# Five extra 512-column TensorE products per step of a recurrent stage

**Profiler page.** One profiled execution on the slowest core, in us unless ns is written; L12 is line 12 of the kernel. 1 busy time (PEld: TensorE's weight loads), 2 busy tenths in 40 slices (PEclk: granted clock), 3 DMA queues, 4 the chain that ended last, 5 costly groups with the idle time before them and its releaser, 6 DMA issues.

```text
span 2616.1 us, 87990 instructions; the slowest of 8 cores (2606.8 to 2616.1 us)
## 1 busy us (share of the span) xinstructions
PE 1897.6 (73%) x35336; PEld 1301.8 (50%) x35424; DVE 1463.3 (56%) x2969; ACT 1223.1 (47%) x2482; POOL 953.2 (36%) x1361
## 2 busy tenths in 40 slices
PE   1599998577777557777755777775577775999756
PEld 0244443466664246666424666642466663434333
DVE  1576541466664546666454666635466666433565
ACT  2422203466554346655434565543466653344553
POOL 0333311454541335544134554413445443321230
PEclk9899999666568866655886565678655667999878
DMA  9355351010000001000000100000000005330202
GB/s 252 92 147 124 75 148 29 2 30 7 8 5 11 4 2 31 14 8 6 10 4 3 32 13 7 6 10 6 2 9 12 8 6 112 105 49 25 57 25 73
DMA packets 45465, 102.39 MB, mean 39 GB/s; under 512 B 4164, under 2 KB 16964, under 8 KB 43272
## 3 DMA queue, kind: packets, MB, share of 16 engines
q1 hardware_dynamic: 28776, 65.75, 7.9%
q0 software_dynamic: 16288, 31.00, 7.5%
HBM read 106.76 MB, written 20.97 MB: 49 GB/s over the span
## 4 chain that ended last, share of the span: by engine, by line
PE 51%; ACT 14%; issue 14%; DVE 9%; POOL 9%; DMA 2%; ACTq 0%; DVEq 0%; SPq 0%; POOLq 0%
PE ps L296 51%; POOL E L310 6%; ACT E L300 5%; DVE E L310 3%; DMA E<-ada 2%; ACT E L935 2%; POOL G L310 2%; ACT E L931 2%; DVE E L313 1%; DVE G L310 1%; ACT E L946 1%; POOL FT L310 1%; ACT E L947 1%; DVE G L313 1%; DVE T L307 0%
## 5 line engine op out<-in xcount | busy, mean ns | idle before, releaser
L296 PE MATMUL ps<-E 64*64 64x64 bf16 (+1 forms) x22652 | 873.3, 235 | 279.6 <-ACT E L300 122.0
L296 PEld LDWEIGHTS ps<-E 64*64 64x64 bf16 x22652 | 765.3, 142 | 391.3 <-issue 381.3
L300 ACT ACTIVATE E<-ps 128x512 bf16<-128x512 f32 (+2 forms) x1064 | 530.1, 518 | 467.8 <-PE ps L296 451.2
L310 POOL TENSOR_TENSOR E<-G,E 128x256 f32<-128x256 bf16 (+2 forms) x272 | 199.8, 735 | 575.7 <-ACT E L935 485.8
L296 PE MATMUL ps<-G,E 64*64 64x64 bf16 (+1 forms) x3516 | 310.3, 239 | 103.6 <-DVE LB L1128 45.9
L310 DVE TENSOR_TENSOR E<-ps,E 128x256 bf16<-128x256 f32 (+1 forms) x704 | 302.2, 442 | 131.0 <-PE ps L296 115.4
L296 PE MATMUL ps<-HT,E 128*128 128x512 bf16 (+1 forms) x1284 | 286.7, 382 | 27.0 <-ACT E L300 13.4
L310 DVE TENSOR_TENSOR E<-ps,CB 128x512 bf16<-128x512 f32 (+1 forms) x400 | 229.0, 601 | 115.4 <-PE ps L296 114.5
L296 PEld LDWEIGHTS ps<-G,E 64*64 64x64 bf16 (+1 forms) x3516 | 219.4, 135 | 125.2 <-issue 117.2
L296 PE MATMUL ps<-HT,G 128*128 128x512 bf16 x803 | 213.7, 417 | 20.7 <-ACT E L912 17.7
L296 PEld LDWEIGHTS ps<-HT,E 128*128 128x128 bf16 (+1 forms) x1312 | 128.4, 99 | 183.2 <-issue 33.7
(11 more groups left out here) (181 smaller groups left out, 2712.8 us busy)
## 6 DMA issues: line engine op xcount, KB each, us to landing
E<-ada SPq DMA_DIRECT2D x48, 512.0 KB, 6.3
G<-xT SPq DMA_DIRECT2D x8, 1024.0 KB, 22.5
E<-ewt POOLq DMA_DIRECT2D x32, 256.0 KB, 8.9
x<-G SPq DMA_DIRECT2D x32, 256.0 KB, 2.1
G<-ewt POOLq DMA_DIRECT2D x32, 256.0 KB, 3.7
E<-ewout POOLq DMA_DIRECT2D x2, 2048.0 KB, 17.7
o_wkv<-E SPq DMA_DIRECT2D x32, 128.0 KB, 1.7
G<-x SPq DMA_DIRECT2D x4, 1024.0 KB, 22.4
```

The costliest lines, as they stand in the source:

```text
L296: return pe.h.matmul(out, lhsT, rhs, start=start, stop=stop)
L300: return act.h.activation(out=out, in_=in_, func=ACT.Copy)
L310: return e.h.tensor_tensor(out=out, in0=a, in1=b, op=op)
```

**Old kernel.**

| | us |
|---|---|
| median of 3 runs | 2648.02 |
| lowest and highest | 2612.97, 2659.35 |
| the profiled execution, its own time | 2617.63 |
| its span on core 0, the slowest | 2616.1 |
| PE busy in that span | 1897.6 (73%) |
| DVE busy | 1463.3 (56%) |
| ACT busy | 1223.1 (47%) |
| POOL busy | 953.2 (36%) |

**Reference program.**

```python
def _wkv7_scan(r, w, k, kk, a, v, s0):
    def step(s, inp):
        r_t, w_t, k_t, kk_t, a_t, v_t = inp
        s_kk = jnp.einsum('zbhvk,zbhk->zbhv', s, kk_t)
        s = (s * w_t[..., None, :] - s_kk[..., :, None] * (kk_t * a_t)[..., None, :]
             + v_t[..., :, None] * k_t[..., None, :])
        return s, jnp.einsum('zbhvk,zbhk->zbhv', s, r_t)
    ...
    s_fin, o = lax.scan(step, s0, xs)
```

**Patch.** A new helper `pe_keep` runs `n` products of a 128x128 operand (`IDB`, the identity) with 512 columns of constants into one bank. It is called in each step with two products ahead of `pe_z0`'s own, one ahead of the gate product, and two ahead of `pe_so`'s own. What they write is read by nobody: the real products that follow overwrite the columns that are read later. In `pe_z0` the claim of `CH0` moves ahead of the waits for VectorE, and in `pe_so` the claim of `CH1` moves to the start.

```diff
@@ pe_lora
         claim(pe, PJ, ('act', 'ta', c, n))
+        pe_keep(pe, PJ, 1)
         mm(pe, PS[PJ][:, 0:256], W2B[p][:, z, :], T1[:, 0, blk * 256:(blk + 1) * 256], True, True)
...
+    def pe_keep(pe, bank, n):
+        for _ in range(n):
+            mm(pe, PS[bank][:], IDB[:], CB[:, B_RST:B_RST + 512], True, True)
...
@@ pe_z0
+        claim(pe, CH0, ('act', 'z0', c, i))
+        pe_keep(pe, CH0, 2)
         pe.wait_ge('dve', 'sb', c, i)
         pe.wait_ge('dve', 'sck', c, i)
-        claim(pe, CH0, ('act', 'z0', c, i))
...
@@ pe_so
+        claim(pe, CH1, ('act', 'ob', c, i) if i < 16 else ('dve', 'ob', c, i))
+        pe_keep(pe, CH1, 2)
         claim(pe, CH0, ('dve', 'dd', c, i))
...
         m.then_inc(*pe.tick('ss', c, i))
-        claim(pe, CH1, ('act', 'ob', c, i) if i < 16 else ('dve', 'ob', c, i))
```

**Predicted.** Engines taking turns in the recurrent stages, none full and TensorE mostly at 1.2 GHz, were taken as the bound; a step going from 9.3 us by +0.3 to +0.7 us over 128 steps adds 40 to 90 us: 2690 us, range 2540 to 2820.

**Effect.** The kernel now needs 1.2% more time.

| | us |
|---|---|
| kernel before, median of 20 runs | 2617.03 |
| changed kernel, median of 20 runs | 2651.83 |
| ratio of the two | 1.0123, 95% interval 1.0104 to 1.0143 |
| span of the profiled executions | 2616.1 before, 2642.7 after |

The account below looks back on a forecast made before the run.

Parts of the forecast that it names:

- That the clock would go up and keep switching: Recurrent stages: TensorE's clock rises after busy stretches, falls after idle ones, and switches back and forth near 0.75.
- How much of the time would be at full clock: Recurrent stages, with the products: half of the time at full clock, mean granted clock near 0.75, from 0.58.
- its own 9.2 us: Warm recurrent step with the five products, put at 9.25 us or a little less.
- its 9.3 us: Recurrent step at the low clock before the change, about 9.3 us with 223 products in the window.
- The price at full clock: Five products per recurrent step cost 1.07 us warm, of which 0.65 us was put on the path.
- a run in which TensorE has no gap: Ahead of the state product: 64 products in 2.13 us, so the pair added there finds little idle time.
- The half-clock step: Recurrent step at half clock: 9.3 us before, about 11.2 us with products adding 1.7 to 2.1 us.
- The sum itself: Half of the time at 9.2 us, half at 11.2: some 10 us a step at worst, +0.3 to +0.7 us.
- The forecast's chances: Whole kernel: 0.27 for faster by over 2%, 0.27 for within 2%, 0.46 for slower by over 2%.
- The strongest way to the other side: Products hold full clock nearly throughout; warm step 8.4 us, 0.9 less, giving 2530 us; faster by over 2% had chance 0.27.

**Why the prediction was right in its direction and wrong in its size.**

The changed kernel took 2651.83 us against 2617.03 us, 1.2% more (1.0123, interval 1.0104 to 1.0143). The forecast was slower, by 40 to 90 us; the spans differ by 27 us.

**The main cause.** The five products raised TensorE's granted clock in the second recurrent stage from 0.58 to 0.85 (two levels, 1.2 and 2.4 GHz), and a usual step wholly at full clock takes 9.06 us with them instead of the 9.64 us of a half-clock step without them. But most steps still have a stretch at half clock, and there the products lie on the chain of waits and cost up to their whole time. With the same products on a 32x32 corner of the array the clock stayed near 0.6, and usual steps at half clock took 12.09 us, 2.44 us more for five products; that kernel was slower by 9.5%. In the changed kernel 62 of 96 late steps (the last 24 of each of the four stages) had such a stretch. As an estimate: every fourth step is longer also at full clock (10.91 us, the median of the three such steps that the changed kernel has on its slowest core), so with full clock everywhere the mean step would be (3 * 9.06 + 10.91) / 4 = 9.52 us. The mean of before was 10.07 us, the measured one 10.27 us. So 128 * 0.55 = 70 us were to be had, and 128 * 0.75 = 96 us went to half-clock stretches: 26 us net.

**Where the clock is lost.** One step in four is long. Of the 24 late long steps on the slowest core 21 had a half-clock stretch, and so had all 24 that follow a long one, but only 17 of the other 48. In the long step TensorE stands idle for 1.81 us for an operand of GpSimd's. Two products more ahead of the first state product, which stands shortly before, cut that wait to 1.38 us, and long steps wholly at full clock rose from 29 of 192 (eight cores) to 55 of 96 (four cores). What brings the clock down in the other steps stays open.

**That the clock would go up and keep switching** was right. The Trainium skill (TensorE: Matmul & The Clock Gate, "Part 1: The HAM clock gate") puts it so: "the default state is throttled, and activity releases the throttle." The traces agree in the direction, 0.58 before and 0.85 after. How much of the time would be at full clock was a term too small: the forecast was a clock of 0.75, half of the time, and over the late steps it was 0.87, three quarters of the time (before 0.60). With three quarters of the time at its own 9.2 us, and the rest at 11.2 us, the forecast would have come to 9.6 us a step, 42 us above its 9.3 us: this term alone takes it to the low end of its 40 to 90 us.

**The price at full clock was the first step that failed.** It was put at 0.65 us on the path (the single product ahead of the gate product, and the pair ahead of the first state product). Measured is 0.21 us. Moving all five products in front of TensorE's waits took a full-clock step from 9.06 to 8.85 us, which is what the single product put between bonus copy and gate product; and taking away the pair ahead of the first state product left it at 9.1 us. (A step wholly at full clock without any added product is in none of the traces.) The reasoning was that the pair goes into a run in which TensorE has no gap, 64 products in 2.13 us. That run was at half clock, though its step had begun at full clock:

```profile
1010.39:1012.52 2.13, 2.13 (x64) 2.00 (x64) 1.56 (x5) 1.45 (x4) 1.83 (x6) 0.50 0.18 62
```

At full clock the chain runs elsewhere: gate product and the run behind it, ScalarE, VectorE's fixed order of operand, bonus, level and mask operations, bonus copy, gate product. A run without gaps at one clock says nothing of slack at the other.

**The half-clock step was the second.** It was put at 9.3 us and 11.2 us with the products. That 9.3 us was the width of the windows, in which products had been counted, and no step's length. Measured from one cumulative sum to the next it is 9.64 us, with every fourth at 11.7 us, 10.2 us in the mean; with five products it is 12.1 us, with every fourth at 13.2 us, 12.4 us in the mean. So most of the error lay in the step without products; their own price, 2.2 us in the mean, was little above the 1.7 to 2.1 us forecast.

**The errors pull apart.** The half-clock step was put too short; the products' price at full clock was put too high, and too little of the time was given to it. The sum itself also slipped: half of the time at 9.2 us and half at 11.2 us make 10.1 us a step, and 9.8 us with 8.7 us in place of 9.2, so that from 9.3 us it is +0.5 to +0.8 us, 63 to 102 us, and not +0.3 to +0.7 us, 40 to 90 us. Measured was +0.2 us. The forecast's chances put 0.46 on slower by over 2% and 0.27 on what came, within 2%.

**The strongest way to the other side**, that the products keep the clock at full nearly throughout, was rightly named, but not reached by these placements. With four products in place of two ahead of the first state product the clock came to 0.95 in the second stage of the fastest core and to 1.00 in its third, and the ratio was still 1.0116 (1.0065 to 1.0166), since the usual full-clock step was then 9.35 us long.

**The rest.** The moved claims were rightly given no time: with them alone the kernel took 2612.45 us beside 2611.47 us (0.9999, 0.9989 to 1.0010). Where products stand decides the sign: with the same five in places where TensorE waits (three before the wait for the bonus copy, one before each of two levels of the triangular solve), the kernel was faster than before, 0.9860 (0.9842 to 0.9878). With only three, the pair ahead of the first state product left out, it was slower than with five, 1.0277 (1.0261 to 1.0294), as the clock in the second stage fell to 0.76. Seven products, five in the waits and that pair, gave no higher clock than five (0.91 against 0.92): only 25 of 192 long steps were wholly at full clock, with a wait of 1.78 us for GpSimd left in them.

**What to carry to other kernels.**

Work that is added to hold a clock must be issued ahead of the wait it is to fill: here the product ahead of the gate product cost 0.21 us behind the wait and nothing that could be seen ahead of it. Look first for the longest wait of the engine, in every kind of step, and count in which steps the clock is lost. Price the work at both clocks, with the chain of waits read from a step at each, since the chain moves to other engines when one gets faster; and look at the time with half measures too, as here three such products cost more than five. Take a step's length from one instruction that runs once a step, not from windows of a width that was chosen.

**What the runs showed of the hardware.**

- Five products of 512 columns with a 128x128 operand brought the clock of the second stage from 0.58 to 0.85; with a 32x32 operand, in the same places and with as many columns, it was 0.63 in the same stretch, and over the late steps of all stages the share at full clock stayed at 0.19, that of before.
- Fewer products in the same places made the kernel slower: five gave 1.0123, three of them 1.0277.
- The clock is lost about the engine's longest wait: with 2.46 us of waiting for GpSimd in every fourth step, none of 192 such steps was wholly at full clock; with 1.38 us, 55 of 96 were.
- At full clock throughout, a step is only 8.85 us long, 8% less than 9.64 us at half clock, though TensorE's clock is twice as fast. In a full-clock step of 9.08 us TensorE is 49.3% of the chain of waits, in the half-clock step 58.5%; VectorE's share rose from 2% to 29%.
